# Turning the last two MLP chunks' activations with transposing DMAs

**Profile.** How to read it: one execution, slowest core, us unless ns; L and a number is a source line. 1 busy time by engine, 2 the same in 40 slices (tenths; PEclk the granted TensorE clock), 3 DMA queues, 4 the chain that set the end, 5 groups by cost and what they waited for, 6 DMA issues and landing times.

```text
span 184.7 us, 2760 instructions; the slowest of 8 cores (183.7 to 184.7 us)
## 1 busy us (share of the span) xinstructions
PE 177.0 (96%) x990; PEld 146.8 (79%) x990; DVE 156.3 (85%) x214; ACT 147.3 (80%) x225; POOL 2.5 (1%) x8
## 2 busy tenths in 40 slices
PE   7889999999999999999999999999999999999980
PEld 7789878878777688887878888888888888888970
DVE  0579996899989998879999999999969999599432
ACT  4689749798957989998699999997799878994112
POOL 0000000000000000000000000000000000000220
PEclk9999999999999999999999999999999999999997
DMA  6999999999999999799999999999999999940003
GB/s 173 241 318 325 326 347 347 330 338 329 307 319 344 331 318 266 279 250 268 349 335 337 340 347 337 338 350 286 309 298 373 318 348 352 333 155 0 4 0 114
DMA packets 15278, 52.56 MB, mean 285 GB/s; under 512 B 1824, under 2 KB 2208, under 8 KB 15264
## 3 DMA queue, kind: packets, MB, share of 16 engines
q1 hardware_dynamic: 14976, 52.12, 86.8%
q10 hardware_dynamic: 288, 0.27, 0.4%
HBM read 51.85 MB, written 0.52 MB: 284 GB/s over the span
## 4 chain that ended last, share of the span: by engine, by line
PE 82%; DMA 8%; DVE 3%; SPq 3%; ACT 1%; issue 0%; ACTq 0%
PE ps L548 20%; PE ps L550 20%; PE ps L549 19%; DMA w_raw<-w_in 8%; PE ps L588 5%; PE ps L664 3%; PE ps L595 3%; SPq L508 3%; PE ps L690 2%; DVE w_lo L1132 2%; PE ps L831 2%; PE ps L646 2%; PE ps L676 1%; PE ps L632 1%; PE ps L648 1%; PE ps L650 1%
## 5 line engine op out<-in xcount | busy, mean ns | idle before, releaser
L1132 DVE TENSOR_TENSOR w_lo<-w_raw,w_hi 128x1024 fp32r<-128x1024 f32 (+1 forms) x58 | 62.6, 1107 | 3.2 <-ACT w_hi L902 2.6
L902 ACT CAST w_hi<-w_raw 128x1024 fp32r<-128x1024 f32 (+1 forms) x58 | 54.5, 967 | 5.5 <-PE ps L550 3.6
L1132 DVE TENSOR_TENSOR late_lo<-late_raw,w_hi 128x1024 fp32r<-128x1024 f32 x24 | 27.8, 1217 | 3.9 <-ACT w_hi L902 3.8
L548 PE MATMUL ps<-w_hi,uT_hi 128*128 128x512 f32 (+1 forms) x72 | 26.6, 369 | 0.0
L550 PE MATMUL ps<-w_hi,uT_lo 128*128 128x512 f32 (+1 forms) x72 | 26.4, 366 | 0.0
L902 ACT CAST w_hi<-late_raw 128x1024 fp32r<-128x1024 f32 x24 | 24.3, 1061 | 2.4 <-PE ps L550 2.4
L548 PE MATMUL ps<-w_hi,x1T_hi 128*128 128x512 f32 x64 | 25.2, 393 | 0.0
L550 PE MATMUL ps<-w_hi,x1T_lo 128*128 128x512 f32 x64 | 24.9, 390 | 0.0
L549 PE MATMUL ps<-w_lo,x1T_hi 128*128 128x512 f32 x42 | 16.4, 389 | 0.0
L549 PE MATMUL ps<-late_lo,uT_hi 128*128 128x512 f32 (+1 forms) x44 | 15.8, 360 | 0.0
L550 PEld LDWEIGHTS ps<-w_hi,uT_lo 128*128 128x128 f32 x72 | 13.6, 189 | 2.2
(11 more groups left out here) (155 smaller groups left out, 327.1 us busy)
## 6 DMA issues: line engine op xcount, KB each, us to landing
w_raw<-w_up SPq DMA_DIRECT2D x21, 512.0 KB, 16.5
late_raw<-w_down SPq DMA_DIRECT2D x19, 512.0 KB, 13.6
w_raw<-w_in SPq DMA_DIRECT2D x16, 512.0 KB, 16.6
w_raw<-w_down SPq DMA_DIRECT2D x13, 512.0 KB, 15.8
w_raw<-w_out SPq DMA_DIRECT2D x8, 512.0 KB, 18.7
w_raw<-xkv SPq DMA_DIRECT2D x8, 384.0 KB, 8.3
early_raw<-w_up SPq DMA_DIRECT2D x6, 512.0 KB, 14.5
late_raw<-w_up SPq DMA_DIRECT2D x5, 512.0 KB, 9.9
```

Of the source, the lines that this page charges most:

```text
L548: nc.tensor.matmul(out, a_hi, b_hi, start=first, stop=False, skip_group_check=shared)
L902: ins = nc.scalar.copy(hi(n), raw(n))
L1132: ins = nc.vector.tensor_tensor(lo(n), raw(n), hi(n).bitcast(F32), ALU.subtract)
```

**Old kernel.**

| what | value |
|---|---|
| time, median of 3 (lowest to highest) | 186.94 us (186.64 to 187.0) |
| the profiled execution's own time | 186.54 us |
| its span on the slowest core | 184.7 us |
| PE busy | 177.0 us (96%) |
| DVE busy | 156.3 us (85%) |
| ACT busy | 147.3 us (80%) |
| share of the chain that ended last: PE | 82% |
| ... DMA | 8% |
| DVE, low part of a piece, L1132 | 1107 and 1217 ns each |
| ACT, high part of a piece, L902 | 967 and 1061 ns each |
| moved by DMA | 52.56 MB, mean 285 GB/s |

**Reference program.**

```python
u = rms_norm(x, norm_mlp_g) @ w_up          # 1024 -> 4096
u = jnp.square(jax.nn.relu(u))
return x + u @ w_down                       # 4096 -> 1024
```

**Change tried.** For chunks 2 and 3 the eight TensorE transposes of each are gone. VectorE copies `u`, half by half, into two planes of 16-bit words (`part_u`); ScalarE issues one transposing DMA for each half (128 x 1024 words, 256 KB); when it has landed, ScalarE puts the words together again (the first copy in `join_high`) and casts the result to the high part (the second); VectorE then takes the low part from on-chip memory instead of from PSUM. Clip and square run half by half for these chunks. Chunks 0 and 1 stay as they were.

```diff
+DMA_TURNED = (2, 3)
+JOIN_AT = (0, HI_SLOTS + 6, HI_SLOTS + 6, HI_SLOTS + 3)
 RELU_AT = (HI_SLOTS - 3,) + (HI_SLOTS - 1,) * (CHUNKS - 1)
 TURN_AT = (HI_SLOTS + 1,) + (HI_SLOTS + 2,) * (CHUNKS - 1)
...
-                return lambda k: turn_u(c) if k == 3 else None
+                return lambda k: turn_u(c) if k == 3 and c not in DMA_TURNED else None
...
+                if c in DMA_TURNED:
+                    for h in range(HALVES):
+                        clip(h)
+                        square_u(h)
+                    return
...
+            def send_parts(c, h):
+                act.wait_ge(u_parted, turned_before(c) + h + 1)
+                if turned_before(c):
+
+                    act.wait_ge(u_joined, turned_before(c))
+                act.dma_start(uT_parts(h).rearrange("p (b t) -> p b t", t=P), u_parts(h),
+                              transpose=True).then_inc(u_parts_turned[h], 16)
+
+            def join_high(c):
+                for h in range(HALVES):
+                    act.wait_ge(u_parts_turned[h], 8 * turned_before(c) + 16)
+                    if turned_before(c):
+
+                        act.wait_ge(uT_lo_ready, 2 * c)
+                    nc.scalar.copy(u_words(uT_whole(h)), uT_parts(h).rearrange("p (w e) -> p w e", w=2)).then_inc(
+                        u_joined, 1)
+                    act.wait_ge(u_joined, turned_before(c) + h + 1)
+                    nc.scalar.copy(uT_hi[:, c % 2, 4 * h:4 * h + 4, :].rearrange("p j q -> p (j q)"),
+                                   uT_whole(h)).then_inc(uT_hi_ready, 1)
...
                 for c in range(CHUNKS):
-                    if n == UP[c] + DT + TURN_AT[c]:
+                    if c in DMA_TURNED:
+                        if n in (UP[c] + DT + RELU_AT[c], UP[c] + DT + RELU_AT[c] + 1):
+                            send_parts(c, n - UP[c] - DT - RELU_AT[c])
+                        if n == UP[c] + DT + JOIN_AT[c]:
+                            join_high(c)
+                    elif n == UP[c] + DT + TURN_AT[c]:
                         uT_high(c)
...
+            def part_u(c):
+                for h in range(HALVES):
+                    dve.wait_ge(sq_done, 2 * c + h + 1)
+                    if turned_before(c):
+
+                        dve.wait_ge(u_parts_turned[h], 8 * turned_before(c))
+                    nc.vector.tensor_copy(u_parts(h).rearrange("p (w e) -> p w e", w=2),
+                                          u_words(u[:, c % 2, half_cols(h)])).then_inc(u_parted, 1)
+
...
-                    if n == UP[c] + DT + TURN_AT[c]:
+                    if c in DMA_TURNED and n == UP[c] + DT + RELU_AT[c] - 1:
+                        part_u(c)
+                    if n == UP[c] + DT + (JOIN_AT if c in DMA_TURNED else TURN_AT)[c]:
                         uT_low(c)
```

More of the change, by code:

```diff
@@ L21 @@
 F32R = mybir.dt.float32r
+U16 = mybir.dt.uint16
 ALU = mybir.AluOpType
@@ L401, in encoder_program @@
         u_turned = sem("u_turned")
+        u_parted = sem("u_parted")
+        u_parts_turned = [sem(f"u_parts_turned{h}") for h in range(HALVES)]
+        u_joined = sem("u_joined")
         uT_hi_ready = sem("uT_hi_ready")
@@ L481, in key_part, with u_words, u_parts, uT_parts @@
             return ap.rearrange("p (t c) -> p t c", c=KV)[:, :, 0:KVH * HD].rearrange("p t (h d) -> p t h d", d=HD)
+        def u_words(ap):
+            return ap.bitcast(U16).rearrange("p (e w) -> p w e", w=2)
+        def u_parts(h):
+            return turned[:, h, :].bitcast(U16)
+        def uT_parts(h):
+            return turned[:, 2 + h, :].bitcast(U16)
+        def uT_whole(h):
+            return pj[:, half_cols(h)]
+        def turned_before(c):
+            return 2 * sum(d < c for d in DMA_TURNED)
         gains = tables[:, (2 * TILES + 4) * HD:].rearrange("p (m k) -> p m k", m=2)
@@ L1074, in relu, with clip, square_u @@
                 act.wait_ge(w_used, UP[c] + DT)
-                for h in range(HALVES):
+                def clip(h):
                     nc.scalar.activation(u[:, c % 2, half_cols(h)], ps[UP_BANKS[c % 2][h]][:, :],
                                          ACT.Relu).then_inc(relu_done, 1)
-                for h in range(HALVES):
+                def square_u(h):
                     act.wait_ge(relu_done, 2 * c + h + 1)
@@ L1081, in relu @@
                     nc.scalar.activation(uh, uh, ACT.Square).then_inc(sq_done, 1)
+                if c in DMA_TURNED:
[4 more added lines that the diff above has]
+                for h in range(HALVES):
+                    clip(h)
+                for h in range(HALVES):
+                    square_u(h)
+            def send_parts(c, h):
[5 more added lines that the diff above has]
+            def join_high(c):
+                for h in range(HALVES):
+                    act.wait_ge(u_parts_turned[h], 8 * turned_before(c) + 16)
[6 more added lines that the diff above has]
+                                   uT_whole(h)).then_inc(uT_hi_ready, 1)
             def uT_high(c):
                 for h in range(HALVES):
-                    act.wait_ge(u_turned, 2 * c + h + 1)
+                    act.wait_ge(u_turned, 2 * c - turned_before(c) + h + 1)
                     nc.scalar.copy(uT_hi[:, c % 2, 4 * h:4 * h + 4, :].rearrange("p j q -> p (j q)"),
@@ L1405, in uT_low @@
                     dve.wait_ge(uT_hi_ready, 2 * c + h + 1)
-                    nc.vector.tensor_tensor(flat(uT_lo[:, c % 2, 4 * h:4 * h + 4, :]), ps[UT_BANKS[h]][:, :],
+                    nc.vector.tensor_tensor(flat(uT_lo[:, c % 2, 4 * h:4 * h + 4, :]),
+                                            uT_whole(h) if c in DMA_TURNED else ps[UT_BANKS[h]][:, :],
                                             flat(uT_hi[:, c % 2, 4 * h:4 * h + 4, :]).bitcast(F32),
```

**Predicted.** TensorE was taken to bound the kernel: 1.8 us of turns removed gives 185.1 us, and about 1 us of waiting near the end leaves some 0.9 us of gain, so 186.1 us, range 184.8 to 189.5 us.

**After the run.** New time over old: 1.1255, so slower.

The changed kernel takes 12.6% more time: the ratio to the kernel before is 1.1255, with a 95% interval from 1.1227 to 1.1282; its undisturbed runs lie between 210.13 and 210.51 us.

What follows compares the result with a forecast made beforehand.

Steps and rivals of the forecast that it cites:

- TensorE sets the pace, and what leaves it comes off the time if nothing makes it wait: From 150 to 162 us TensorE is busy all 12.00 us at clock 1.00; removed turns shorten the time unless new waits arise.
- A gain of 0.89 us for each chunk: Removing eight TensorE turns between matmuls saves 0.89 us a chunk, 1.8 us for two; the bare sum is 185.1 us.
- Word copies of 1 us each: For each chunk, two word copies on VectorE and two on ScalarE, estimated at 1 us each from a 1.05 us cast.
- joins and casts of a chunk: ScalarE joining and casting both halves of chunk 3, claimed to take 3.2 us, to about 166.7 us.
- Chunk 2 has a whole up product to spare.: Chunk 2's two 256 KB DMAs have a whole up product's time available; no delay was given a size.
- Chunk 3 is the tight one, and TensorE waits about 1 us near the end, for the last low parts of the weights: After chunk 3's joins, VectorE ends the last weight piece near 172.6 us; TensorE waits about 1 us, leaving some 0.9 us gain.
- the 4 us allowed: Chunk 3's first DMA leaves near 159.5 us and must be back when ScalarE joins near 163.5 us.
- The other side: Transposing DMAs take 5 us or more or hold ScalarE; second lands some 3 us late: 188.8 us; chance of slower 0.40.

**Why the prediction was wrong.**

The main cause: chunk 2's activations travel by DMA while the weights fill the DMA engines, and as 256 KB in 1056 packets of about 250 bytes, 66 for each of 16 engines. The engines pass the two queues' packets one for one (467 and 467 from 145 to 150 us), so each small packet has to let one of the weights' 3.5 KB packets by. The two halves together, 132 packets on an engine, took 30.2 us from the first issue to the last landing: some 4.5 us until the first packet moved, then 0.19 us a packet. ScalarE was held 11.3 us by the second issue and 8.9 us more by the landing, cast no weights meanwhile, and TensorE ran dry for 5.9 and 7.6 us. Three runs on a chip on which the kernel before takes 193.09 us show it: with the weights all but not loaded and the turning kept the kernel took 192.99 us; with plain copies in 256-byte packets and nothing turned it took 211.81 us, and in 2 KB packets 192.28 us. On a chip on which the kernel before takes 187.32 us, the change on chunk 2 alone took 206.03 us.

The Trainium skill, page "DMA: Bandwidth & Descriptors", section "Queues, rings and completion order", says that an engine goes round its queues packet by packet, and that a packet usually holds some 9 to 17 descriptors. The traces agree with the turns (467 packets against 467) and not with the size for this queue: what takes a turn here is a single piece of some 250 bytes. An estimate from the page's figure would be 4 to 7 turns of an engine for a half, where the trace has 66.

Point by point:

- *TensorE sets the pace, and what leaves it comes off the time if nothing makes it wait.* The condition is what failed. With the turns of both chunks gone, 1.8 us by the distances of matmuls in the trace of before, TensorE waited 16.0 us more.
- *A gain of 0.89 us for each chunk.* Not confirmed even where nothing went wrong: with chunk 3 alone turned by DMA, TensorE waited nowhere in the profiled run and the ratio was 1.0011 (0.9981 to 1.0042). Why the gain is missing there stays open; the clock was 0.81 to 0.92 in that stretch.
- *Word copies of 1 us each.* VectorE's took 0.68 us and ScalarE's 1.33 us. The sum is as forecast, by two errors that cancel; ScalarE's joins and casts of a chunk took 3.9 us and not 3.2.
- *"Chunk 2 has a whole up product to spare."* This is the step that failed. There was room, 8.5 and 9.0 us from the sends to the joins in the run with the weights all but not loaded, but no landing time was set against it: the DMA share of 1.01 was named and put at nothing in the sum. The halves landed 17.9 and 28.0 us after their issues, and the second issue held ScalarE for 11.3 us.
- *Chunk 3 is the tight one, and TensorE waits about 1 us near the end, for the last low parts of the weights.* Chunk 3's DMAs landed in 2.8 and 3.2 us with the engines free, less than the 4 us allowed. But the wait was another one: TensorE never waited for those last pieces, and waited 2.5 us in the changed kernel, and 2.6 us with the weights all but not loaded, at the start of its last product for the low part of the turned activations, which had no term. With chunk 3 alone, at the lower clock, it did not wait. The sum also had a slip: the last piece, ready at 172.6 us and asked for at 172.9 less 1.8 us, makes the wait 1.5 us and the time 186.6 us.
- *The other side: DMAs of 5 us or more, or ones that hold ScalarE while they are issued, for 188.8 us.* Both happened, but at chunk 2 and at 28.0 and 11.3 us, and so the size was far off: both ways were seen as possible, their place and their size were not.
- *What no step held: the clock.* Behind each wait the granted clock was at a half for some us (0.50 from 170 to 174 us), and matmuls started 0.43 us apart instead of 0.23. Of the 23.7 us by which the span grew, 16.0 us are waits, 0.7 us a later arrival at this part and the remaining 8.8 us slower matmuls, less 1.8 us for the turns.

**What to carry to other kernels.**

Before a small DMA is put on a path with a deadline, count its packets for each engine and multiply by the time of one turn beside the stream that it meets, not by bytes over bandwidth. Here an estimate of 4.5 us to start and 66 packets at 0.19 us gives 17 us for the first half; measured were 17.9 us, where 256 KB took 2.8 to 3.9 us with the engines free. The transposing DMAs here had 1056 packets for 256 KB, so their place is where the bulk stream is over or paused. And an engine that issues a DMA can be held by the issue itself, with all the work behind it. Issuing them from an engine that does not feed the bottleneck is the next thing to try; no run here did.

**What the runs showed that I had not expected.**

- The issue of a transposing DMA takes 1.25 to 2.5 us of its engine's time with the DMA engines free, 2.1 us for the first among the weights, and 11.3 us for the second, while the first was still under way (10.9 to 12.2 us on the eight cores). What ends the hold is not shown. Plain copies in 256-byte packets were held too, 5.6 us at the longest, those of 2 KB at most 0.52 us.
- The weights felt it little: 3.19 MB of them moved from 140 to 150 us in the changed kernel and 3.41 MB in the kernel before, 6% less, while the second half took 28.0 us to land. By far the most of the delay falls on the small packets.
- A transposing DMA lands about as late as plain copies in packets of about the same size (28.0 and 26.7 us). The Trainium skill, page "Advanced Engine Details and Errata", section "X-Bar Transpose (TRN2)", says that transposing DMAs are as fast as ordinary ones; these runs agree, for ordinary ones in packets as small.
